# Crossing stage borders one token stream after the other in a two-block transformer kernel

**Trace summary.** How to read it: one execution, slowest core, us unless ns; L and a number is a source line. 1 busy time by engine, 2 the same in 40 slices (tenths; PEclk the granted TensorE clock), 3 DMA queues, 4 the chain that set the end, 5 groups by cost and what they waited for, 6 DMA issues and landing times.

```text
span 3282.6 us, 47123 instructions
## 1 busy us (share of the span) xinstructions
PE 3111.3 (95%) x19044; PEld 2748.7 (84%) x19044; DVE 2034.7 (62%) x2134; ACT 983.5 (30%) x1025; POOL 654.8 (20%) x640
## 2 busy tenths in 40 slices
PE   7999989999989999899998799999989999999899
PEld 3888879978868888688887599899878999988899
DVE  6653356757376443864428767586687757658764
ACT  1111223212122121211123444333533333343433
POOL 0210100114111010110100022131371304228110
PEclk9999999999999999999999999999999999999999
DMA  7533235322245333453333467596546859754464
GB/s 276 179 128 90 90 104 179 113 93 78 90 134 161 116 90 101 131 166 103 98 123 119 168 203 249 161 272 217 184 167 183 267 203 259 237 181 167 150 184 155
DMA packets 501652, 522.55 MB, mean 159 GB/s; under 512 B 15732, under 2 KB 433830, under 8 KB 501478
## 3 DMA queue, kind: packets, MB, share of 16 engines
q1 hardware_dynamic: 498536, 513.76, 48.5%
q0 software_dynamic: 2944, 6.32, 0.9%
HBM read 518.97 MB, written 1.05 MB: 158 GB/s over the span
## 4 chain that ended last, share of the span: by engine, by line
PE 81%; DVE 10%; ACT 3%; POOL 2%; issue 2%; DMA 2%; SPq 0%; DVEq 0%; ACTq 0%; POOLq 0%
PE ps L1967 29%; PE ps L2038 15%; PE ps L2122 15%; PE ps L2007 8%; PE ps L2146 6%; DVE wl L1144 2%; PE ps L1913 2%; ACT wh L773 1%; PE ps L2070 1%; DMA wraw<-in_ffn_w_out 1%; PE ps L2378 1%; POOL wst L743 1%; POOL lnp L749 1%; DVE x L1240 1%; PE ps L1953 1%
## 5 line engine op out<-in xcount | busy, mean ns | idle before, releaser
L1144 DVE TENSOR_TENSOR wl<-wraw,wh 128x2048 fp32r<-128x2048 f32 x341 | 847.4, 2485 | 646.4 <-ACT wh L773 639.8
L773 ACT ACTIVATE wh<-wraw 128x2048 fp32r<-128x2048 f32 x341 | 652.6, 1914 | 927.4 <-PE ps L2038 430.4
L1967 PE MATMUL ps<-xh,wh 128*128 128x512 f32 (+1 forms) x1600 | 598.4, 374 | 18.2 <-DVE xl L1196 15.5
L1967 PE MATMUL ps<-xh,wl 128*128 128x512 f32 (+1 forms) x1600 | 597.0, 373 | 0.0
L1967 PE MATMUL ps<-xl,wh 128*128 128x512 f32 (+1 forms) x1600 | 595.6, 372 | 0.0
L1117 DVE SCALAR_TENSOR_TENSOR acc<-mraw,svec,acc 128x1024 f32<-128x1024 f32 x329 | 427.1, 1321 | 20.8 <-DMA mraw<-in_w_mod 7.9
L2122 PE MATMUL ps<-xh,wh 128*128 128x258 f32 x1408 | 402.8, 286 | 5.3 <-DVE xl L1308 4.2
L2122 PE MATMUL ps<-xh,wl 128*128 128x258 f32 x1408 | 398.9, 283 | 0.0
L2122 PE MATMUL ps<-xl,wh 128*128 128x258 f32 x1408 | 398.5, 283 | 0.0
L617 POOL CAST hh<-ht 128x256 f32 (+1 forms) x176 | 116.7, 663 | 1283.7 <-DVE ht L1488 949.9
L1967 PEld LDWEIGHTS ps<-xh,wh 128*128 128x128 f32 x1600 | 305.7, 191 | 75.2 <-issue 19.4
(11 more groups left out here) (387 smaller groups left out, 4912.0 us busy)
## 6 DMA issues: line engine op xcount, KB each, us to landing
wraw<-in_ffn_w_in SPq DMA_DIRECT2D x352, 512.0 KB, 5.1
wraw<-in_ffn_w_out SPq DMA_DIRECT2D x176, 512.0 KB, 4.0
mraw<-in_ada_w SPq DMA_DIRECT2D x72, 1024.0 KB, 7.0
mraw<-in_w_mod SPq DMA_DIRECT2D x64, 1024.0 KB, 5.9
wraw<-in_gmlp_w_in SPq DMA_DIRECT2D x48, 512.0 KB, 4.4
wraw<-in_mix_w_in SPq DMA_DIRECT2D x48, 512.0 KB, 4.7
wraw<-in_gmlp_w_out SPq DMA_DIRECT2D x24, 512.0 KB, 3.9
first_w<-in_w_mod SPq DMA_DIRECT2D x8, 1024.0 KB, 13.4
```

What stands on the lines that cost most here:

```text
L773: act.activation(wh[:, slot], wraw[:, slot], ACT.Copy).then_inc(whi_done, 1)
L1144: dve.tensor_tensor(wl[:, slot], wraw[:, slot], wh[:, slot].bitcast(F32), ALU.subtract)\
L1967: m = pe.matmul(ps[:, bank, 0:width], a, b, start=k == p == 0, stop=k == KD - 1 and p == 2)
```

**Timings so far.**

- median of three runs: 3293.95 us
- profiled execution: 3284.43 us, span 3282.6 us
- TensorE busy: 3111.3 us (95%)
- VectorE busy: 2034.7 us (62%)
- ScalarE busy: 983.5 us (30%)
- chain that ended last: TensorE 81%, VectorE 10%, ScalarE 3%
- mean granted TensorE clock: 0.971
- 16 transposes of one stream, TensorE (at 461.34 us): 1.91 us
- last output matmul of stage 0 to first projection matmul of stage 1: 450.39 to 475.28 us

**Reference program.**

```python
def ffn_sublayer(x, shift, scale, gate, w_in, w_out, ln_g, ln_b):
    y = swiglu(modulate(x, shift, scale), w_in, w_out)
    return layer_norm(ALPHA * x + 0.5 * gate * y, ln_g, ln_b)

def first_block(...):
    for i in range(DEPTH):                       # DEPTH = 2
        m_lat, m_ctx = modulation(c, w_mod[i], b_mod[i]), modulation(c_ctx, w_mod[i], b_mod[i])
        x_lat = ffn_sublayer(x_lat, m_lat[0], m_lat[1], m_lat[2], ffn_w_in[i, 0], ffn_w_out[i, 0], ...)
        x_ctx = ffn_sublayer(x_ctx, m_ctx[0], m_ctx[1], m_ctx[2], ffn_w_in[i, 0], ffn_w_out[i, 0], ...)
        # mixer: gmlp on each stream for i == 0, attention of lat over lat + ctx for i == 1
        x_lat = layer_norm(ALPHA * x_lat + m_lat[5] * y_lat, ...)     # x_ctx too, if not last
        x_lat = ffn_sublayer(x_lat, m_lat[6], ...)                    # x_ctx too, if not last
    return x_lat
```

**Patch.** The last two output units of a stage are taken as a pair (`out_pair`): both units on the two tiles of stream 0, then both on the two tiles of stream 1, each tile signalled as it is done. VectorE takes, normalises and prepares stream 0, then stream 1 (`border`), with the splits of the next two weight units in between. The next stage begins with `begin_two`: transposes of stream 0, the first two projection units on stream 0, transposes of stream 1, the same two units on stream 1, and then `gate_rows`. The dummy matmuls (`keep_going`) are left out at these borders. Stage 0 begins in the same way. The modulation of the next stage is placed by new tables (`TWO_MODS`, `TWO_LOADS`, `TWO_COLUMNS`), and stream 1 is transposed into PSUM banks 4 to 7 and not 0 to 3. The diff is cut to its core; the gMLP stage is changed like the feed-forward stage.

```diff
-FF_MODS = (2, 4, 6, 8, 10, 12, 14, 16, 18, 20, 22, 23)
+FF_MODS = (2, 4, 6, 8, 10, 12, 14, 16, 18, 20, 22, 24)
+TWO_MODS = (2, 2, 3, 4, 5, 5, 6, 7, 8, 8, 9, 10)
+TWO_LOADS = (3, 4, 5, 6, 6, 7, 8, 9, 9, 10, 11, 12)
+TWO_COLUMNS = (4, 7)
...
-                    last = act.activation(ptmp[:, c, kc], ps[:, kc // 2, (kc % 2) * T:(kc % 2 + 1) * T], ACT.Identity,
+                    last = act.activation(ptmp[:, c, kc], ps[:, 4 * c + kc // 2, (kc % 2) * T:(kc % 2 + 1) * T], ACT.Identity,
...
+                    if two(s):
+                        split_next(s["n_unit"])
...
+            def border(s, nxt, u, tiles, by):
+
+                added = []
+
+                def take(i):
+
+                    c, t = divmod(i, TT)
+                    if i < 2 * TT - 1:
+                        dve.wait_ge(y_tile, tiles + i + 1)
+                    else:
+                        dve.wait_ge(w_used, u)
+                    if c:
+                        steps.wait(added[t])
+                    steps.link(dve.tensor_tensor(by[t][:], ps[:, 2 * i:2 * i + 2].rearrange("p a b -> p (a b)"), gate[:, c], ALU.mult))
+                    if i == TT - 1:
+                        dve.sem_inc(y_half, 1)
+                    elif i == 2 * TT - 1:
+                        dve.sem_inc(y_evac, 1)
+                    added.append(steps.mark(dve.scalar_tensor_tensor(out=x[:, c, t], in0=x[:, c, t], scalar=1.0, in1=by[t][:],
+                                                                     op0=ALU.mult, op1=ALU.add)))
+
+                take(0)
+                take(1)
+                steps.wait(added[1])
+                layer_norm(0)
+                split_next(nxt["n_unit"] - 1)
+                take(2)
+                prepare_half(nxt, 0, 0)
+                split_next(nxt["n_unit"])
+                take(3)
+                steps.wait(added[3])
+                layer_norm(1)
+                prepare_half(nxt, 1, 1)
+                gates(nxt)
...
-                if s["block"] == 1:
-                    for k, c in enumerate(s["streams"]):
-                        prepare_half(s, k, c)
+                if s["i"] == 0:
+                    prepare_half(s, 0, 0)
+                    split_next(s["n_unit"])
+                    prepare_half(s, 1, 1)
+                    gates(s)
+                elif s["block"] == 1 and not two(s):
+                    prepare_half(s, 0, 0)
                     gates(s)
...
+                        if two(s) and g == 0:
+                            for i in range(n):
+                                if i:
+                                    split_next(u0 + i)
+                                for sec, q in two_mods(i):
+                                    mod_unit(nxt, sec, q)
+                                evac(i, i % 2, 0)
+                                if i in TWO_COLUMNS:
+                                    mod_end(nxt, TWO_COLUMNS.index(i))
+                        else:
+                            phase(n, u0, 2 if g else 8, evac, None if g else nxt)
...
-                        phase(n // 2 - 1, u0 + n + 1, 2)
+                        last = g == 1 and two(s)
+                        phase(n // 2 - (2 if last else 1), u0 + n + 1, 2)
                         u0 += n + n // 2
-                        take_y(s, s["post"], 4 if one else 0, u0, g == 0, s["n_tile"] + g * (W // P - 1),
-                               by_one if one else zt if g else zm)
+                        if last:
+                            border(s, nxt, u0, s["n_tile"] + W // P - 1, zt)
+                        else:
+                            take_y(s, s["post"], 4 if one else 0, u0, True, s["n_tile"], by_one if one else zm)
...
-                    unit(0, (0, 1))
+                    for n in (0, 1):
+                        mod_unit(nxt, 0, n)
                     k_part = nrm1[:, 16:24]
                     sums("k", tm1[:, 0:2].rearrange("p a (n d) -> p (a n) d", d=HD), k_part)
                     unit(1)
...
+            def transposes(s, c=0):
+
+                r = s["n_tr"] + c
+                pe.wait_ge(x_ready, s["n_pre"] + c + 1)
+                pe.wait_ge(tr_act, r)
+                pe.wait_ge(tr_dve, r)
+                for t in range(TT):
+                    for kc in range(KD):
+                        off = (kc % 2) * T + t * P
+                        m = pe.transpose(ps[:, 4 * c + kc // 2, off:off + P], x[:, c, t, kc * P:(kc + 1) * P], ident[:])
+                m.then_inc(tr_done, 1)
...
+            def begin_two(s, part):
+
+                u0, q0 = s["n_unit"], s["n_inq"]
+                for c in range(2):
+                    transposes(s, c)
+                    for i in range(2):
+                        pe.wait_ge(wlo_done, u0 + i + 2)
+                        pe.wait_ge(pair_free, q0 + i)
+                        m = part(i, c, 2 * (s["n_tr"] + c) + 1 if i == 0 else None)
+                        if c:
+                            m.then_inc(w_used, 1)
+                gate_rows(s)
...
+            def features_of(slot, bank, r, c, ready=None):
+
+                for k in range(KD):
+                    if ready and r == 0 and k in (0, KD // 2):
+                        pe.wait_ge(pre_ready, ready + (k > 0))
+                    at, tokens = slice(k * CW + r * P, k * CW + (r + 1) * P), slice(c * T, (c + 1) * T)
+                    for p, (a, b) in enumerate(parts(wh[:, slot, at], wl[:, slot, at], now[0][:, k, tokens], now[1][:, k, tokens])):
+                        m = pe.matmul(ps[:, bank, tokens], a, b, start=k == p == 0, stop=k == KD - 1 and p == 2)
+                return m
+
+            def out_pair(u, chunk0, ready, halves=None):
+
+                for i in range(2):
+                    pe.wait_ge(wlo_done, u + i + 2)
+                ready()
+                for c in range(2):
+                    for i in range(2):
+                        slot = (u + i) % 2
+                        for t in range(TT * c, TT * c + TT):
+                            for kk in range(2):
+                                chunk = chunk0 + 2 * i + kk
+                                at = slice(chunk * 2 * T + t * P, chunk * 2 * T + (t + 1) * P)
+                                x_hi, x_lo = halves(chunk, t) if halves else (hh[:, at], hl[:, at])
+                                for half in range(2):
+                                    w = slice(kk * D + half * 512, kk * D + (half + 1) * 512)
+                                    for p, (b, a) in enumerate(parts(wh[:, slot, w], wl[:, slot, w], x_hi, x_lo)):
+                                        m = pe.matmul(ps[:, 2 * t + half], a, b, start=False, stop=i == kk == 1 and p == 2,
+                                                      skip_group_check=i == 0)
+                            if i == 1 and t < 2 * TT - 1:
+                                m.then_inc(y_tile, 1)
+                        if c:
+                            m.then_inc(w_used, 1)
...
-                if s["block"] == 1:
+                if s["block"] == 1 and not two(s):
                     gate_rows(s)
-                    if s["i"]:
-                        keep_going(3, 16)
+                    keep_going(3, 16)
                     transposes(s)
-                    if len(s["post"]) == 1 and len(s["streams"]) == 1:
-                        keep_going(7, 16)
+                    keep_going(7, 16)
...
+                        if both and g == 0:
+                            q0 = s["n_inq"]
+
+                            def part(i, c, ready):
+                                for r in range(2):
+                                    m = features_of((u0 + i) % 2, 2 * i + r, r, c, ready)
+                                return m
+
+                            begin_two(s, part)
+                            for i in range(2, n):
+                                pe.wait_ge(wlo_done, u0 + i + 2)
+                                pe.wait_ge(pair_free, q0 + i)
+                                for r in range(2):
+                                    m = features((u0 + i) % 2, 2 * (i % 2) + r, r, slice(0, W), W, False)
+                                m.then_inc(w_used, 1)
+                                if i in TWO_COLUMNS:
+                                    columns(nxt, TWO_COLUMNS.index(i))
...
-                    unit(0)
-                    unit(1)
+                    begin_two(s, key_part)
                     unit(2)
```

More of the change, by code:

```diff
@@ L415, in ff_mods, with two_mods, two @@
             return [(n // 4, n % 4) for n, at in enumerate(FF_MODS) if at == idx]
+        def two_mods(idx, table=TWO_MODS):
+            return [(n // 4, n % 4) for n, at in enumerate(table) if at == idx]
+        def two(s):
+            return s is not None and len(s["streams"]) == 2
         def sections(s, sec):
@@ L483, in load, with first_phase, last_mod @@
                     sp.dma_start(dst, a).then_inc(wraw_full[slot], 16)
+            def first_phase(n, src, nxt, by_column=False):
+                for idx in range(n):
```

(76 more changed lines are left out.)

89 lines of the change are left out of this document (51 added, 38 removed).

**Estimate beforehand.** TensorE was taken to bound the kernel, waiting at borders for a serial VectorE chain. Losses of 12 (three borders) + 9 (attention) + 8 (stage 0) = 29 us led to 3320 us, slower, range 3288 to 3344.

**Effect.** Change in run time: +1.4%.

The changed kernel takes 3335.99 us (median of four runs, 3333.09 to 3338.62) against 3289.45 us for the kernel before (four runs, 3283.73 to 3296.24). The ratio is 1.014, with a 95% interval of 1.0114 to 1.0167: slower by some 46 us. The time lies in the forecast range and on the forecast side, 16 us above the 3320 us named. The changed kernel was not run again there, so a difference between an experiment and its 3335.99 us is sure only to some 3 us.

The account below looks back on a forecast made before the run.

Parts of the forecast that it names:

- the balance of a border: At a border between two-stream stages: 29 us of exposed work and new waits against 24.9 us pause plus 2.6 us low clock.
- three waits are new: At a border: 4.6 us idle before the pair, 5.4 us gate matmuls on TensorE's path, 5.9 us VectorE work behind them.
- The first stream's takes and layer norm: At a border: 5.5 us (453.78 to 459.30) hidden beside the pair's second half.
- the wait ahead of the pair: Before the last two output units: second unit's weights rounded late, 1.9 us copy and 2.5 split, 4.6 us idle.
- the gate matmuls: At a border: 5.4 us, until then beside VectorE's chain, come onto TensorE's path.
- the low clock: At borders: two or three idle spells without dummy matmuls may each cost another 2 us.
- Three borders: Three borders between two-stream stages lose about 4 us each, 12 us in all.
- Attention: At the attention border: two modulation units, four steps of 1.3 us, also precede the third split; about 9 us lost.
- Stage 0: At the first stage's start: waits with nothing to hide, 16.7 us until first projection become about 25, about 8 us lost.
- The other side: Gate matmuls and third split find slack, clock stays high: four borders win 9 us each, 3266 us; chance 0.13 faster by over 0.3%.

**Why the prediction was right, and where its sizes were off.**

**The main cause.** The change takes a stage border one token stream after the other, so that VectorE's work for one stream is done beside TensorE's work for the other. It took a pause of 24.9 us out of each border between two-stream stages and put back 26 to 27 us of waits, transposes and gate matmuls in other places, more at the attention stage and at the first stage, with TensorE at its lower clock (1.2 and not 2.4 GHz) for longer. The kernel went from 3289.5 to 3336.0 us, ratio 1.014 (1.0114 to 1.0167). Up to the second block the profiled run fell 54.6 us behind. TensorE was idle for 153.7 us there and not 104.9, of which 11.7 us only stand where dummy matmuls ran before, so 37 us are new time without useful work; and its useful matmuls (all but the dummies) ran at the low clock for 139.1 us and not 105.6, which at half the pace is some 17 us.

The largest new wait is the one behind the gate matmuls, where VectorE copies the gate before it splits the third weight unit: moving that copy behind the split in four stages gave 14.5 us back (3321.5 us), moving it in the attention stage too gave 20.7 (3315.3 us; the 6 us between the two are within the spread of the runs). Dummy matmuls in the idle spells behind the transposes, which leave all waits for weights as they are, gave 12.8 us (3323.2 us); that is the clock. Going back to output units that are not paired gave 8.6 us (3327.4 us). All three together gave 29.5 of the 46.5 us (3306.5 us), and the rest is lost for the most part in the attention stage. The kernel before took 3292.4 us beside the first four of these runs and 3289.5 beside the changed kernel, so each of their gains may be up to 3 us larger.

**Right: the balance of a border.** The forecast was that 13 us of transposing and preparing stay exposed, that three waits are new, and that 29 us stand against the old pause of 24.9 us and 2.6 us of low clock behind it. Traced: transposes and preparation 6.56 and 6.45 us, a wait ahead of the pair of 4.37 us, gate matmuls 3.4 us, and a wait behind them of 6.08 us (5.37 in the feed-forward stages), 26.9 us in all at the first border, and 26.2 at the two behind it. The first stream's takes and layer norm were forecast to be hidden, and were (VectorE made them from 451.40 to 462.22 us, and the pair ended at 465.36); the 5.5 us given for both (453.78 to 459.30 us before) are the layer norm alone.

**Right: the wait ahead of the pair.** With two slots, the last unit can be rounded only when TensorE has left the unit two before it: 1.9 us of ScalarE and 2.5 of VectorE, forecast 4.6 us, measured 4.37 to 4.43 at each of four borders. The Trainium skill (Trainium Kernel Development and Optimization, Best Practices) names double-buffering as the way to overlap DMA with compute. Here it holds of two slots that ScalarE and VectorE fill: with the units not paired the last five of a stage went through in 56.16 us without an idle spell, and a pair that holds both slots at once gives the overlap away, 4.4 us each time.

**Mis-sized: the gate matmuls.** They were taken at 5.4 us and took 3.6 us (3.4 us of TensorE's time, with the overlap). The row of before was of eight matmuls that began after an idle spell, at the low clock; here they follow 96 projections. An error of 2 us a border to the slow side, which hid a part of the clock that was left out, by luck.

**Mis-sized: the low clock.** The prediction had it as a remark (two or three spells "may each cost another 2 us") and did not carry it through: 29 against 24.9 + 2.6 us is 1.5 us a border without that remark and 5.5 to 7.5 with it, and the 4 us that it went on with are neither, but 29 less 24.9, with the clock left out on both sides. Measured were 4.4, 7.0 and 7.1 us a border, near the sum that has the remark in it. Up to the second block the granted clock was at the low level for 184.3 us after the change and for 136.5 us before. With 20 short dummy matmuls after each of ten sets of transposes it was 153.6 us, 96 projections at the first border took 11.14 and not 13.41 us, and the kernel 12.8 us less. The forecast should have had some 13 us or more for it. (The mean granted clock of the whole run, 0.961 and not 0.971, overstates this: in the second block, where the kernels are alike, the low clock held for 73.1 us and not 51.2, and that block took no longer, 1171.7 us and 1172.0.) The Trainium skill (TensorE: Matmul & The Clock Gate, HAM oscillation) tells of a kernel whose waits between groups of matmuls lower the clock again and again, and prices it at half the throttled time. By that rule, as an estimate, the 47.8 us more would be 24 us, and the 30.7 us that the dummies saved 15. The traces show less of the first, since a part of that time was idle: useful matmuls ran at the low clock for 33.5 us more, some 17 us. With the second they agree: 30.3 us less, some 15, of which the kernel kept 12.8.

**Three borders, 12 us forecast.** Stages 1 to 3 lose 4.4, 7.0 and 7.1 us from third unit to third unit, 18.5 us. Waits, transposes and gate matmuls come to 2.0, 1.4 and 1.1 us more than the old pauses, 4.5 us for three borders. The other 14 us are the same work done more slowly: the pairs took 5.4 us longer than their matmuls had before, the first two projection units of a stage 5.4 us, and what lies between the third unit and the pair 3.2 us. Nearly all of it is the clock, which was at the low level for a part of each; half-width matmuls at the upper level account for about 1 us of it.

**Attention, 9 us forecast.** The wait behind the gate matmuls was seen, with the two modulation units in it (12.49 us), and its third unit is 13.8 us further behind than the stage before. What was missed is what follows. Another 13.3 us are lost up to the second block: TensorE is idle for 4.4 us more there than before (31.1 and 26.7), and is busy at the low clock for 31.2 us and not 14.9, some 8 us by half. VectorE, which waits 14.20 us for the gate matmuls and in the kernel before made modulation units and turned keys beside two full-width units, stays behind as well; this shows when the first wait is taken away. With the split moved ahead of that work the third unit starts 13.4 us sooner and the second block only 4.4 us, since TensorE then waits 7.65 us for the keys and 3.38 us for the modulation.

**Stage 0, 8 us forecast, 9.0 measured.** Both streams are ready there, so that there was nothing to hide.

**The other side.** The prediction's strongest case for a faster kernel was that gate matmuls and third split find slack and that the clock stays high; it was priced at 3266 us. That did not happen. Only with the split put ahead of the gate copy, single output units and dummy matmuls all at once did the third unit of every stage start 1 to 8 us ahead of the kernel before, and that kernel was still slower, by 0.5% (0.35 to 0.69%, 3306.5 us against 3289.2): it lost 20.6 us between attention's third unit and the second block.

In sum: 12 + 9 + 8 = 29 us forecast and 46.5 us measured; 18.5 + 13.8 + 9.0 = 41.3 us in the profiled runs up to attention's third unit, and 13.3 us behind it that the forecast did not have.

**What to carry to other kernels.**

A serial chain that is split to run beside two halves of the work needs every producer in its queue free at the right time: list for each engine what it does in order, and look for an instruction that waits for the *end* of the other engine's new work (here the gate copy, 15.9 us of VectorE idle) with work behind it that is needed sooner. Grouping units that share a double buffer makes a new wait of one refill ahead of the group. Cutting one long idle spell into several short ones does not save the cost of the clock, and may raise it; count that cost for each spell.

**What was not expected of the hardware.**

The clock went low also behind short idle spells between stretches of full work: 96 full-width matmuls behind a wait of 4.37 us took 24.1 us and not 22. With the output units not paired, 16 transposes behind a wait of 2.5 us took 3.3 to 3.5 us at three borders and 1.97 us at the fourth, and with the gate copied later 32 column matmuls behind a wait of 2.01 us took 6.0 us. So even two microseconds cost something here, but not each time.

Dummy matmuls were no sure means. Of ten sets of 20, each begun about 2.1 us after the transposes and all alike but for what went before, five ran at the upper level (2.5 us) and five for a part at the low one (3.3 to 4.1 us). The projections behind all ten ran faster than without them, 96 in 11.1 to 12.4 us and not 12.7 to 14.1. Put behind a longer stretch of idle time (2.56 + 3.54 us, with transposes at the low clock between) the same 20 took 4.45 us, and the first projection started 3 us later than without them. What decides between the two cases was not found out.
